# Gating products spread over the first attention steps, their position mixing placed inside the last projection chunk

**Profile.** One profiled execution on the slowest core, in us unless ns is written; L12 is line 12 of the kernel. 1 busy time (PEld: TensorE's weight loads), 2 busy tenths in 40 slices (PEclk: granted clock), 3 DMA queues, 4 the chain that ended last, 5 costly groups with the idle time before them and its releaser, 6 DMA issues.

```text
span 731.1 us, 8714 instructions
## 1 busy us (share of the span) xinstructions
PE 600.6 (82%) x3014; PEld 470.0 (64%) x3014; DVE 431.2 (59%) x658; ACT 308.1 (42%) x500; POOL 127.0 (17%) x158
## 2 busy tenths in 40 slices
PE   4879996999998999999999911998888788988800
PEld 4438875988983675677888710776767676766600
DVE  4319466784049464456535475577767776777438
ACT  5115141303113463456301142466676667777421
POOL 2040223110003000000300004220312142310064
PEclk9768998999999999999999865898999999999955
DMA  9995301231641191060921206599999899997374
GB/s 336 386 345 178 107 9 51 79 130 63 228 169 65 31 382 49 2 232 6 368 115 78 91 35 252 192 355 335 364 338 340 341 363 364 360 353 290 143 266 194
DMA packets 47023, 153.26 MB, mean 210 GB/s; under 512 B 3756, under 2 KB 8892, under 8 KB 39184
## 3 DMA queue, kind: packets, MB, share of 16 engines
q1 hardware_dynamic: 35728, 115.91, 43.3%
q0 software_dynamic: 7392, 25.91, 9.8%
q10 hardware_dynamic: 3872, 11.03, 3.8%
HBM read 131.31 MB, written 21.53 MB: 209 GB/s over the span
## 4 chain that ended last, share of the span: by engine, by line
PE 46%; DMA 22%; DVE 20%; issue 6%; ACT 3%; POOL 2%; SPq 1%; ACTq 0%; DVEq 0%; POOLq 0%
DMA big<-w 17%; PE bank L1282 9%; PE bank L1284 9%; PE bank L1283 9%; DVE big_r L1205 6%; PE bank L1453 3%; DMA big<-w_ada 3%; PE bank L1415 2%; PE bank L1278 2%; PE bank L1431 2%; PE bank L1398 2%; DVE hu L1024 2%; PE bank L1503 1%; PE bank L1417 1%; PE bank L1292 1%
## 5 line engine op out<-in xcount | busy, mean ns | idle before, releaser
L744 ACT ACTIVATE big_r<-big 128x2048 fp32r<-128x2048 f32 x40 | 76.5, 1914 | 72.6 <-DMA big<-w 71.8
L1205 DVE TENSOR_TENSOR big_r<-big,big_r 128x2048 fp32r<-128x2048 f32 x40 | 91.4, 2286 | 23.7 <-ACT big_r L744 23.6
L1282 PE MATMUL bank<-big_r 128*128 128x512 f32 (+1 forms) x264 | 101.1, 383 | 3.3 <-DVE hu_r L894 3.3
L1283 PE MATMUL bank<-big_r 128*128 128x512 f32 x200 | 79.6, 398 | 0.0
L1284 PE MATMUL bank<-big_r 128*128 128x512 f32 (+1 forms) x184 | 66.9, 363 | 0.0
L1284 PE MATMUL bank<-big_r,hu_r 128*128 128x512 f32 x160 | 64.0, 400 | 0.0
L1282 PE MATMUL bank<-hu_r,rs_r 128*128 128x512 f32 x80 | 37.4, 467 | 29.7 <-DVE rs_r L1222 15.4
L1282 PEld LDWEIGHTS bank<-big_r 128*128 128x128 f32 x264 | 54.6, 207 | 9.9 <-issue 3.4
L1283 PEld LDWEIGHTS bank<-big_r 128*128 128x128 f32 x200 | 42.7, 213 | 6.6
L562 POOL COPY small<-small 128x1 uint32 (+1 forms) x20 | 19.8, 991 | 151.7 <-PE bank L1561 147.1
L1282 PEld LDWEIGHTS bank<-hu_r,rs_r 128*128 128x128 f32 x80 | 17.3, 216 | 40.5 <-DVE rs_r L1222 19.4
(11 more groups left out here) (247 smaller groups left out, 1355.4 us busy)
## 6 DMA issues: line engine op xcount, KB each, us to landing
big<-w SPq DMA_DIRECT2D x40, 1024.0 KB, 7.1
big<-w_ada SPq DMA_DIRECT2D x12, 2048.0 KB, 14.8
big<-w_in SPq DMA_DIRECT2D x5, 2048.0 KB, 9.4
cc<-w SPq DMA_DIRECT2D x10, 1024.0 KB
xt<-w SPq DMA_DIRECT2D x10, 1024.0 KB, 8.1
slot_out<-rs ACTq DMA_DIRECT2D x20, 512.0 KB, 4.7
slot_out<-zero SPq DMA_DIRECT2D x1, 5120.0 KB, 31.4
big<-w_out SPq DMA_DIRECT2D x2, 2048.0 KB, 11.0
```

Of the source, the lines that this page charges most:

```text
L744: nc.scalar.activation(w13_hi[p][:, v, :], w13_raw[v], ACT.Copy).then_inc(w13_hi_ready, 1)
L1205: V.tensor_tensor(w13_lo[p][:, v, :], w13_raw[v], w13_hi[p][:, v, :].bitcast(F32), ALU.subtract).then_inc(w13_lo_ready, 1)
L1282: T.matmul(out, lhs[0], rhs[0], start=start, stop=False)
L1283: T.matmul(out, lhs[0], rhs[1], start=False, stop=False)
```

**Timings so far.**

| quantity | before |
|---|---|
| time, median of 3 runs | 731.87 us (731.23 to 732.29) |
| profiled execution: its own time | 733.09 us |
| profiled execution: span | 731.1 us |
| PE busy | 600.6 us (82%) |
| DVE busy | 431.2 us (59%) |
| ACT busy | 308.1 us (42%) |
| granted TensorE clock, mean | 0.907 of full speed |

**Computes.**

```python
p = h @ w_in                                     # 640 x 2560: q, k, v, gu, gv, 512 columns each
a = attend(q, k, v)                              # 8 heads; latent tiles add a position bias
# spatial gating, 4 channel groups of 128, chunks of 128 positions
u = jax.nn.gelu(gu).reshape(B, nc, CHUNK, SGU_GROUPS, SGU_GROUP_DIM)
vv = _layer_norm(jax.nn.gelu(gv).reshape(...), ln_w, ln_b)
sv = jnp.einsum('gpq,bnqgc->bnpgc', w_s, vv) + b_s.T[:, :, None]
sg = (u * sv).reshape(B, L, SGU_WIDTH)
x = x + g1 * (jnp.concatenate([a, sg], axis=-1) @ w_out)
x = x + g2 * _moe(h2, ...)                       # 16 experts, top 2
```

**Change tried.** The position-mixing products of tile t are issued right after the projection product number 22 + t of 28 (numbers 20 to 27 are the `gu` chunk), and VectorE adds the bias `b_s` into the buffer `vv` whole tile by whole tile. The multiplication with `uT` is done by channel group, two instructions for each group (context, then the four latent tiles at once), one group in each of attention steps 0 to 3. The 14 bias pieces move from steps 0 to 6 (two a step) to steps 4 to 8 (three a step, two in the last). The filler products of TensorE (`keep_busy`) that stood between the position-mixing products are gone. The first attention step's scores no longer wait for `catT`, and the context tile's attention rows use the same buffer as the others.

```diff
+        sgu_behind = {len(proj) - 6 + t: t for t in range(TILES)}
...
-            dve.wait_ge(proj_out, len(proj))
             for t in range(TILES):
                 dve.wait_ge(sgu_done, t + 1)
-                s = sgu_sum[t % 2]
-                link(V.tensor_tensor(s, banks[4 + t % 2][:].rearrange("p (g n) -> p g n", g=GROUPS),
-                                     bsg.rearrange("p (g n) -> p g n", g=GROUPS), ALU.add))
-                V.tensor_tensor(positions(catT[:, 4:8, :], t), s, positions(uT, t), ALU.mult).then_inc(sgu_out, 1)
+                V.tensor_tensor(vv[:, t, :], banks[4 + t % 2][:], bsg, ALU.add).then_inc(sgu_summed, 1)
+
+            def gated(g):
+                if g == 0:
+                    dve.wait_ge(proj_out, len(proj))
+                    dve.wait_ge(sgu_summed, TILES)
+                gs = slice(g * P, (g + 1) * P)
+                V.tensor_tensor(catT[:, 4 + g, 0:P], vv[:, 0, gs], uT[:, g, 0:P], ALU.mult).then_inc(sgu_out, 1)
+                V.tensor_tensor(catT[:, 4 + g, P:].rearrange("p (n t) -> p t n", t=4), vv[:, 1:, gs],
+                                uT[:, g, P:].rearrange("p (n t) -> p t n", t=4), ALU.mult).then_inc(sgu_out, 1)
...
-                if n < HEADS - 1:
-                    bias_piece(2 * n)
-                    bias_piece(2 * n + 1)
+                if n < GROUPS:
+                    gated(n)
+                for i in range(3 * (n - GROUPS), min(3 * (n - GROUPS) + 3, 2 * len(bias_pieces))):
+                    if i >= 0:
+                        bias_piece(i)
...
+            def sgu(t):
+                if t == 0:
+                    pe.wait_ge(norms_in, 96)
+                    pe.wait_ge(nT_copied, 2 * TILES)
+                pe.wait_ge(raw_normed, 2 * TILES + t + 1)
+                if t >= 2:
+                    pe.wait_ge(sgu_summed, t - 1)
+                for g in range(GROUPS):
+                    ins = T.matmul(banks[4 + t % 2][:, g * P:(g + 1) * P], vv[:, t, g * P:(g + 1) * P],
+                                   wsT[:, g * P:(g + 1) * P], start=True, stop=True)
+                ins.then_inc(sgu_done, 1)
...
                 ins.then_inc(proj_done, 1)
+                if n in sgu_behind:
+                    sgu(sgu_behind[n])
                 for i in norm_T_behind.get(n, ()):
                     norm_T(i)
-
-            pe.wait_ge(raw_normed, 3 * TILES)
-            pe.wait_ge(norms_in, 96)
-            pe.wait_ge(nT_copied, 2 * TILES)
-            for t in range(TILES):
-                if t >= 2:
-                    pe.wait_ge(sgu_out, t - 1)
-                for g in range(GROUPS):
-                    ins = T.matmul(banks[4 + t % 2][:, g * P:(g + 1) * P], vv[:, t, g * P:(g + 1) * P],
-                                   wsT[:, g * P:(g + 1) * P], start=True, stop=True)
-                ins.then_inc(sgu_done, 1)
-                keep_busy(banks[7][:, 0:256] if t < TILES - 1 else banks[7][:])
-            keep_busy(banks[7][:])
...
             pe.wait_ge(cache_in, 64)
-            pe.wait_ge(sgu_out, TILES)
+            pe.wait_ge(sgu_summed, TILES)
+            pe.wait_ge(proj_out, len(proj) - 2)
             scores(0)
+            pe.wait_ge(proj_out, len(proj))
```

More of the change, by code:

```diff
@@ L126, in build @@
         po, po_r = sb_both("po", 2 * D)
-        sgu_sum = [po[:, s * 512:(s + 1) * 512].rearrange("p (g n) -> p g n", g=GROUPS) for s in range(2)]
         pT = [po[:, s * 640:(s + 1) * 640].rearrange("p (j n) -> p j n", j=5) for s in range(2)]
@@ L139, in build @@
         sq = [rs[:, (2 + s) * 512:(3 + s) * 512] for s in range(2)]
-        o_rows[0] = rs[:, 0:AW]
         y_sb = rs[:, 0:D]
@@ L227, in build @@
             "proj_done", "proj_out", "raw_ready", "raw_normed", "nT_done", "nT_copied", "normed_ms")]
-        new_out, sgu_done, sgu_out, row_in, row_out = [sem(n) for n in (
-            "new_out", "sgu_done", "sgu_out", "row_in", "row_out")]
+        new_out, sgu_done, sgu_summed, sgu_out, row_in, row_out = [sem(n) for n in (
+            "new_out", "sgu_done", "sgu_summed", "sgu_out", "row_in", "row_out")]
         bm_ready, scored, win_ready, nmax_ready, exp_done, pT_done, pT_dve, pT_act = [sem(n) for n in (
@@ L513, in _ @@
             pool.dma_start(slab, rpb_runs).then_inc(slab_in, 16)
-            pool.wait_ge(sgu_out, TILES)
+            pool.wait_ge(sgu_summed, TILES)
             nc.gpsimd.memset(norms[:, 0:3 * 512], 0.0).then_inc(bias_zeroed, 1)
@@ L700, in round_sg @@
                 if j == 0:
-                    act.wait_ge(sgu_out, TILES)
+                    act.wait_ge(sgu_out, 2 * GROUPS)
                     act.wait_ge(aT_done, 1)
@@ L1020, in bias_piece @@
                     dve.wait_ge(slab_in, 16)
-                    dve.wait_ge(sgu_out, TILES)
+                    dve.wait_ge(sgu_out, 2 * GROUPS)
                 keys = bass.AP(slab.tensor, slab.offset + COLS * (rel + 1) + odd * RPB_W,
```

**After the run.** Slower: a run takes 0.56% more time than it did.

| quantity | before | after |
|---|---|---|
| time, median of 20 runs each | 731.66 us | 734.80 us |
| ratio to before | | 1.0056 (95% interval 1.0032 to 1.0080) |
| profiled execution: its own time | 733.09 us | 737.48 us |
| profiled execution: span | 731.1 us | 735.5 us |
| DVE busy | 431.2 us | 432.0 us |

The kernel is slower by 3.1 us by the medians and by 0.56%, some 4 us, by the ratio. The chip has a second, slower state that a few executions fall into; ratios leave these executions out and medians count all. First the page of the kernel after: 40 equal slices of 18.4 us with the granted clock in tenths.

What follows compares the result with a forecast made beforehand. VectorE was taken to set the pace after the projections, TensorE from near step 8. Of 4.7 us gained at the first gating product, 1.5 were left at step 8's transposes: 731.9 - 1.5 = 730.4 us, range 729.0 to 732.3.

Steps and rivals of the forecast that it cites:

- steps 0 to 3: Early attention steps, VectorE's gating multiplications: 2.0 to 2.1 us each, 8.2 us in all.
- the projections' end: Five mixing products of 0.91 us on an always busy TensorE end the projections 4.6 us later, near 213.7 us.
- the first gating product: VectorE after the projections: can start near 214.8 us where the bias began at 219.5, 4.7 us gained.
- steps 4 to 7: Attention steps with three bias pieces on VectorE: 1.9 x 1.5 + 0.4 = 3.25 us each, 13.0 in all.
- Step 8's maximum: Attention, after the steps with three bias pieces: comes near 235.6 us.
- step 8's transposes: Where TensorE takes over in attention: near 237.7 us against 239.2, leaving 1.5 us of the 4.7 gained.
- the sum: From the first gating product near 214.8 us, 8.2 and 13.0 us of steps lead to step 8's transposes near 237.7.
- the prediction's last: From step 8 to the end: later loads and attention carry the 1.5 us gain on whole, 731.9 - 1.5 = 730.4 us.
- the load of the second group: After step 8: the end of the first w_ada group starts this 21.4 us load.
- The prediction's own way to a slower kernel: Steps 4 to 8: TensorE's clock falls, about 733.5 us; chance of slower by over 0.2% was 0.13.
- The reason given: Steps 4 to 8: TensorE near 65% busy, and the fillers at the projections' end gone, might let the clock fall.

**Why the prediction was wrong.**

Main cause: the change puts five position-mixing products ahead of the end of the projections, and the third and fourth loads of `w_ada` can start only when the projections are done with their ring slots. They started 4.4 us later, counted from the chunk's first product (213.98 instead of 209.19 us in the two traces, 0.35 of it from earlier stages), and the last landed at 228.0 us, while TensorE, in attention sooner than before, came to them at 223.9. It stood idle over 3 us in step 5, and its clock ran at 0.50 of full speed from 227 to 244 us. With the mixing products put back behind the projections and all else as changed, the kernel took 729.6 us, 0.9978 of the kernel before, where the changed kernel has 1.0056. In the traces, counted from the start of the last projection chunk, that is 2.3 us gained by the end of attention instead of 3.5 lost.

Point by point:

- The prediction put the projections' end near 213.7 us and the first gating product near 214.8. The trace has 214.0 and 214.81. Right: the five mixing products added 4.44 us where it said 4.6.
- It gave steps 0 to 3 2.05 us each. They took 1.7 (maxima at 214.40 and 221.16 us), a little better.
- It gave steps 4 to 7 3.25 us each. Steps 4 and 5 took 3.4 and 3.2, but from step 6's maximum to step 7's passed 5.5 us (227.78 to 233.28). VectorE stood 2.2 us for transposes that TensorE issues behind the waiting `w_ada` products. Step 8's maximum, forecast near 235.6, still came at 236.6.
- It put step 8's transposes at 237.7 us. They came at 242.5, behind products that TensorE ran at half clock. In the kernel with the mixing products back behind the projections they came at 237.3, shifted to the start of the kernel before. That the sum comes so close is partly luck: the first gating product came 1.0 us later there than forecast (215.8), steps 0 to 3 took 1.6 us each and not 2.05, and from step 8's maximum to its transposes passed 2.4 us and not 2.1. The three bias pieces were priced rightly (3.27 us a step against 3.25). What the sum lacked was the load.
- The step that failed is the prediction's last, that the gain reaches the end: "The later loads and the attention should carry that on whole". The later projection end was charged to the start of attention, and not to the two loads that the same event releases. The prediction knew the load of the second group and never asked when the first group's lands. The trace of before let it be asked: the loads went out from 209.2 us, the second of them landed at about 223.7 (issued at 209.8, 13.9 us to landing), and TensorE came to them only at 230.4. That slack of 6.7 us was enough for a later load or for an earlier step 5, and the change used both at once: 4.4 us on one side and 6.5 (230.4 - 223.9) on the other.
- The prediction's own way to a slower kernel was a falling clock, at 733.5 us and 13%. The clock did fall. The reason given, a TensorE about 65% busy in the bias steps, was not the main one: without the late load it was 56% busy there and the trace shows clock 1.00. With TensorE kept busy over the wait by four filler products, whose results nobody uses, a short fall did come, about 3.5 us long, shortly after a gap of 1.90 us in front of step 8's transposes, so that reason may have a smaller part.
- Between the changed kernel and the one with the mixing products back behind the projections lie 5.8 us by the end of attention (2.3 gained against 3.5 lost). They have two parts, the clock and the wait, and the clock's is at least as large. With fillers in steps 5 to 7 the clock stayed at 1.00, and attention ended 3.0 us earlier than in the changed kernel, at a total of 731.2 us, although the load took 1.7 us longer to come. Counted from the load's landing it ended 4.8 us earlier. The rest, between 1.0 and 2.8 us with up to 0.8 of it the price of such fillers, is the wait itself, which TensorE's order hands on to VectorE; why the load took longer is not shown, so the division stays that wide. In the kernel before, with only these two loads held back until the first exponentials, the clock fell in the same way and the ratio was 1.0169 (1.0105 to 1.0232, four executions). The late load brings the fall without the rest of the change.

The Trainium skill, "TensorE: Matmul & The Clock Gate", section "HAM oscillation — how this bites in real kernels", tells the same mechanism: a wait for a DMA between stretches of products lets the clock drop, and the products behind it start slow. The traces agree, with 3.07 us of idle time in the changed kernel and 2.97 in the kernel before with the loads held back, each with clock 0.50 behind it.

**What to carry to other kernels.**

When work moves ahead of an event, list everything that the event releases, the loads that reuse its buffers first, and set each one's landing against the time at which its user will now come. A wait for a load on TensorE is dearer than its length: here it held up the transposes queued behind the products and VectorE, which waited for those, and the clock was down for 17 us. Where two edits each use the same slack, a later load and an earlier consumer, check them together.

**What the runs showed of the hardware.**

- The low clock outlasted its cause. In the changed kernel TensorE was busy for nearly all of 228 to 244 us and yet stayed at 0.50 until about 244. In the kernel with four fillers the clock was back after about 3.5 us. The two stretches differ in what ran before the fall (an idle gap of over 3 us, with the clock down from 2 us into it, against one of 1.90 us); the runs don't settle what sets the length.
- Gaps of nearly the same length ended differently: 1.87 us before step 8's transposes left the clock at 1.00, 1.90 us at the same place in another kernel was followed by 0.50, which began 1.6 us after the gap's end. The Trainium skill, "TensorE: Matmul & The Clock Gate", section "What's actually happening", says that the place of a clock change varies from run to run with the phase of the monitor. The pair fits that and does not prove it, being two kernels with one trace each.
- A low busy share alone did not bring the fall: 5.07 of 9 us at clock 1.00, while 6.94 of 9 us with one long gap had 0.56.
